# Softmax-weighted sums in two halves of the heads, with the first values product inside the second half

### What is the reference?

```python
p = jax.nn.softmax(logits, axis=-1).astype(v.dtype)
return jnp.einsum('bhqk,bqkhd->bqhd', p, vg)
...
merged = jax.nn.sigmoid(ga) * (y_a @ w_up_a[l]) + jax.nn.sigmoid(gb) * (y_b @ w_up_b[l])
h = h + merged @ w_out[l]
h = h + 0.5 * swiglu(rmsnorm(h, norm_ffn2[l]), ffn2_w_gate[l], ffn2_w_up[l], ffn2_w_down[l])
```

### Which lines change?

The DSA groups are split: for two halves of the heads (heads 0, 1, 4, 5, then 2, 3, 6, 7), each of the 8 feature tiles is summed with 256 columns, which are two runs of 128. The first values product (`values(0)`, `dv0`) stands after the first tile of the second half, the transposes of its result after the sixth, and `values(1)` at the end. The count that frees the "tokens" slot becomes that of all 24 groups.

```diff
...
 
             return x.rearrange("p (g j) t -> p g j t", g=2)
 
+        def pair_heads(x, half):
+
+            return x.rearrange("p (a b n) -> p a b n", a=2, b=2)[:, :, half, :]
+
         def sq_of(n, m):
 
             return sq[m % 2] if n or m < 2 or m >= 6 else (zg, sg, g2, actf)[m - 2]
...
 
 
         late_free = {"bias": (s["lm_ok"], TILES), "gla": (s["lg_first"], 1), "rows": (s["pt_mm"], TILES + 2),
-                     "tokens": (s["zt_mm"], 2 * KT), "values": (s["ring_used"], plain.index("gv1") + 1)}
+                     "tokens": (s["zt_mm"], 3 * KT), "values": (s["ring_used"], plain.index("gv1") + 1)}
 
         def ring_free(name):
 
...
                    .then_inc(s["gn_sq"], 1)
                 act.wait_ge(s["gn_sq"], j + 1)
             root(orms[:, :], ossq[:, :], s["gn_rms"])
-            for m in range(KT):
-                act.wait_ge(s["zt_mm"], KT + m + 1)
-                act.activation(zT[:, m, :], pb[:, m % 2, :], ACT.Copy).then_inc(s["zt_ok"], 1)
-                if m == 1:
-                    act.wait_ge(s["yat_mm"], 1)
-                    act.activation(halves(yaT[:, :].rearrange("p (k t) -> p k t", t=OWN)), by_token(3), ACT.Copy)\
-                       .then_inc(s["yaT_ok"], 1)
-
             def part_of(x, c):
 
                 return halves(x[:, :].rearrange("p (k t) -> p k t", t=OWN))[:, :, 2 * c:2 * c + 2, :]
...
             def cols(c):
                 return slice(c * PART, (c + 1) * PART)
 
-            for c in range(2):
+            def yb_out(c):
                 act.wait_ge(*ring_free(f"dv{c}"))
                 act.activation(ybtok[:, cols(c)], pb[:, YB_BANKS[c], 0:PART], ACT.Copy).then_inc(s["yb_ev"], 1)
-            for c in range(2):
+
+            def yb_T(c):
                 act.wait_ge(s["ybt_mm"], c + 1)
                 act.activation(part_of(ybT, c), by_token((6, 2)[c], 2), ACT.Copy).then_inc(s["ybT_ok"], 1)
+
+            for half in range(2):
+                for m in range(KT):
+                    act.wait_ge(s["zt_mm"], (half + 1) * KT + m + 1)
+                    act.activation(pair_heads(zT[:, m, :], half), pb[:, m % 2, 0:PART].rearrange("p (a n) -> p a n", a=2),
+                                   ACT.Copy).then_inc(s["zt_ok"], 1)
+                    if (half, m) == (0, 3):
+                        act.wait_ge(s["yat_mm"], 1)
+                        act.activation(halves(yaT[:, :].rearrange("p (k t) -> p k t", t=OWN)), by_token(3), ACT.Copy)\
+                           .then_inc(s["yaT_ok"], 1)
+                    if (half, m) == (1, 1):
+                        yb_out(0)
+            yb_T(0)
+            yb_out(1)
+            yb_T(1)
             for c in range(2):
                 act.wait_ge(s["mt_mm"], c + 1)
                 act.activation(part_of(mT, c), by_token((3, 2)[c], 2), ACT.Copy).then_inc(s["mT_ok"], 1)
...
             pe.wait_ge(s["ukeep_ok"], 1)
             own_part(GATE_BANKS[2], "gb1", lambda k: ukeep[:, k - KT // 2, :], BANK, 1)
 
-            def weighted(m, bank, cols):
-
-                n_out = cols.stop - cols.start
-                pe.matmul(pb[:, bank, 0:n_out], utok0[0:3 * STACK, m * P:(m + 1) * P], pT0[0:3 * STACK, cols],
+            def weighted(m, bank, rows, out):
+
+                pe.matmul(out(pb[:, bank, 0:PART]), utok0[0:3 * STACK, m * P:(m + 1) * P], rows(pT0[0:3 * STACK, :]),
                           start=True, stop=False)
                 for c, (t0, n) in enumerate(CHUNKS):
                     if c:
-                        mm = pe.matmul(pb[:, bank, 0:n_out], utok[0:n, c - 1, m * P:(m + 1) * P], pT[0:n, c - 1, cols],
+                        mm = pe.matmul(out(pb[:, bank, 0:PART]), utok[0:n, c - 1, m * P:(m + 1) * P], rows(pT[0:n, c - 1, :]),
                                        start=False, stop=c == len(CHUNKS) - 1)
                 mm.then_inc(s["zt_mm"], 1)
 
...
             for m in range(KT):
                 if m >= 2:
                     pe.wait_ge(s["zt_ok"], m - 1)
-                weighted(m, m % 2, slice(AH * OWN, ROWS))
+                weighted(m, m % 2, lambda x: x[:, AH * OWN:ROWS], lambda x: x)
 
             def gla_values(j):
                 if j == 0:
...
 
             pe.wait_ge(s["pt_ok"], 2 * (TILES + 2))
             pe.wait_ge(s["pl_ok"], TILES + 2)
-            for m in range(KT):
-                if m < 2:
-                    pe.wait_ge(s["zt_ok"], KT - 1 + m)
-                else:
-                    pe.wait_ge(s["zt_ok"], KT + m - 1)
-                weighted(m, m % 2, slice(0, AH * OWN))
-                if m == 0:
-                    pe.wait_ge(s["ya_ok"], 2)
-                    transposes(3, yatok, 4).then_inc(s["yat_mm"], 1)
-                if m == 2:
-                    pe.wait_ge(s["yaT_ok"], 1)
-                    own_product(4, ("ua0", "ua1"), lambda k: yaT[:, k * OWN:(k + 1) * OWN], BANK)
-
-
-            for j in range(4):
-                name = f"dv{j // 2}"
-                if j % 2 == 0:
-                    pe.wait_ge(*loaded(name))
-                for k in range(KT):
-                    if j == 0:
-                        pe.wait_ge(s["zt_ok"], KT + k + 1)
-                    for g in range(2):
-                        h = 4 * g + j
-                        c = (j % 2) * 2048 + (2 * k + g) * DH
-                        mm = pe.matmul(pb[g * OWN:(g + 1) * OWN, YB_BANKS[j // 2], (j % 2) * DH:(j % 2 + 1) * DH],
-                                       zT[:, k, h * OWN:(h + 1) * OWN], ring_at(name)[:, c:c + DH],
-                                       start=k == 0, stop=k == KT - 1)
-                if j % 2:
-                    mm.then_inc(s["ring_used"], 1)
-
-
+            def values(c):
+
+                name = f"dv{c}"
+                pe.wait_ge(*loaded(name))
+                for j in range(2):
+                    for k in range(KT):
+                        if j == 0:
+                            pe.wait_ge(s["zt_ok"], (c + 1) * KT + k + 1)
+                        for g in range(2):
+                            h = 4 * g + 2 * c + j
+                            o = j * 2048 + (2 * k + g) * DH
+                            mm = pe.matmul(pb[g * OWN:(g + 1) * OWN, YB_BANKS[c], j * DH:(j + 1) * DH],
+                                           zT[:, k, h * OWN:(h + 1) * OWN], ring_at(name)[:, o:o + DH],
+                                           start=k == 0, stop=k == KT - 1)
+                mm.then_inc(s["ring_used"], 1)
 
             def part_T(bank, src, c, ready, done):
 
...
                 for j in range(2):
                     mm = pe.transpose(pb[:, bank, j * P:(j + 1) * P], src[:, (2 * c + j) * P:(2 * c + j + 1) * P], ident[:, :])
                 mm.then_inc(s[done], 1)
+
+            for half in range(2):
+                for m in range(KT):
+                    pe.wait_ge(s["zt_ok"], (half + 1) * KT + m - 1)
+                    weighted(m, m % 2, lambda x: pair_heads(x[:, 0:AH * OWN], half),
+                             lambda x: x.rearrange("p (a n) -> p a n", a=2))
+                    if (half, m) == (0, 1):
+                        pe.wait_ge(s["ya_ok"], 2)
+                        transposes(3, yatok, 4).then_inc(s["yat_mm"], 1)
+                    if (half, m) == (0, 4):
+                        pe.wait_ge(s["yaT_ok"], 1)
+                        own_product(4, ("ua0", "ua1"), lambda k: yaT[:, k * OWN:(k + 1) * OWN], BANK)
+                    if (half, m) == (1, 0):
+                        values(0)
+                    if (half, m) == (1, 5):
+                        part_T(6, ybtok, 0, "yb_ev", "ybt_mm")
+            values(1)
 
             def part_mm(bank, pair, x, c, ks, ready=None):
 
...
                 return mm
 
             first, second = range(0, 4), range(4, 8)
-            for c in range(2):
-                part_T((6, 2)[c], ybtok, c, "yb_ev", "ybt_mm")
+            part_T(2, ybtok, 1, "yb_ev", "ybt_mm")
             ub, wo = ("ub0", "ub1"), ("wo0", "wo1")
             for name in ub:
                 pe.wait_ge(*loaded(name))
```

### What did one profiled run look like?

The page is one execution under the profiler, slowest core; times in us unless marked ns, Lnnn a source line. Parts: engine busy times, 40 slices in busy tenths (PEclk is TensorE's granted clock), DMA queues, the critical chain, the costliest instruction groups (busy, mean ns, idle before and its releaser), DMA issues. The chain is left out here.

```text
span 717.1 us, 11231 instructions; the slowest of 8 cores (707.6 to 717.1 us)
## 1 busy us (share of the span) xinstructions
PE 681.2 (95%) x4955; PEld 570.3 (80%) x4955; DVE 281.4 (39%) x345; ACT 206.6 (29%) x314; POOL 201.1 (28%) x140
## 2 busy tenths in 40 slices
PE   5699999999999999999999989989999999999875
PEld 4699999899999999999999988835666844753343
DVE  3863263265326423543354776294523000011101
ACT  4332322222222222222222634217635320111010
POOL 2532633543364245424542442010080000000000
PEclk8989999999999999999999999999999999999989
DMA  8233833842552233213421322456981798699992
GB/s 237 72 108 88 278 106 82 277 142 74 165 188 74 59 99 128 72 57 104 143 64 45 108 106 110 164 225 202 320 317 57 299 327 314 216 322 330 328 353 123
DMA packets 24503, 123.42 MB, mean 172 GB/s; under 512 B 2864, under 2 KB 5680, under 8 KB 19976
## 3 DMA queue, kind: packets, MB, share of 16 engines
q1 hardware_dynamic: 23344, 121.14, 51.4%
q10 hardware_dynamic: 1112, 1.57, 0.7%
HBM read 122.42 MB, written 0.28 MB: 171 GB/s over the span
## 5 line engine op out<-in xcount | busy, mean ns | idle before, releaser
L412 POOL TENSOR_TENSOR wl<-raw,wh 128x1024 fp32r<-128x1024 f32 (+2 forms) x96 | 175.3, 1829 | 263.5 <-ACT wh L470 263.5
L740 PE MATMUL pb<-xh,wh 128*128 128x264 f32 x784 | 163.3, 290 | 12.7 <-DVE xl L1189 10.9
L740 PE MATMUL pb<-xl,wh 128*128 128x264 f32 x784 | 161.6, 288 | 0.0
L740 PE MATMUL pb<-xh,wl 128*128 128x264 f32 x784 | 161.3, 287 | 0.0
L470 ACT ACTIVATE wh<-raw 128x1024 fp32r<-128x1024 f32 (+2 forms) x97 | 80.6, 831 | 263.5 <-PE pb L740 241.6
L740 PEld LDWEIGHTS pb<-xh,wh 128*128 128x128 f32 x784 | 124.0, 191 | 16.0 <-issue 7.9
L740 PEld LDWEIGHTS pb<-xl,wh 128*128 128x128 f32 x784 | 123.3, 191 | 0.0
L740 PEld LDWEIGHTS pb<-xh,wl 128*128 128x128 f32 x784 | 123.2, 191 | 0.0
L740 PE MATMUL pb<-ah,wh 128*128 128x264 f32 x352 | 71.8, 285 | 0.0
L740 PE MATMUL pb<-ah,wl 128*128 128x264 f32 x352 | 71.6, 285 | 0.0
L740 PE MATMUL pb<-al,wh 128*128 128x264 f32 x352 | 71.6, 285 | 0.0
(11 more groups left out here) (251 smaller groups left out, 613.1 us busy)
## 6 DMA issues: line engine op xcount, KB each, us to landing
ring<-in_w_own SPq DMA_DIRECT2D x20, 2048.0 KB, 12.5
raw<-in_w_up SPq DMA_DIRECT2D x44, 512.0 KB, 3.8
ring<-in_w_own SPq DMA_DIRECT2D x20, 512.0 KB, 5.4
raw<-in_w_down SPq DMA_DIRECT2D x32, 256.0 KB, 2.7
late_gla<-in_w_own SPq DMA_DIRECT2D x3, 2048.0 KB, 16.3
late_bias<-in_w_own SPq DMA_DIRECT2D x3, 2048.0 KB, 19.3
late_rows<-in_w_own SPq DMA_DIRECT2D x3, 2048.0 KB, 21.0
ring<-in_w_own SPq DMA_DIRECT2D x3, 1536.0 KB, 24.5
```

The lines of the kernel that those rows point to most:

```text
L412: pool.tensor_tensor(wl[:, g % SPLIT, 0:cols], raw[:, g % RAW, 0:cols], f(wh[:, g % SPLIT, 0:cols]), ALU.subtract).then_inc(s["w_lo"], 1)
L740: mm = pe.matmul(pb[:, b + i, 0:HALF], w, x[:, k, i * HALF:(i + 1) * HALF], start=k == 0 and n == 0, stop=k == kts - 1 and n == 2)
```

### How long did it take before?

| | us |
|---|---|
| median of 3 runs (lowest, highest) | 719.78 (719.17, 720.16) |
| the profiled execution, its time | 718.96 |
| its span, on the slowest core (core 4) | 717.1 |
| spans of the eight cores | 707.6 to 717.1 |
| PE busy | 681.2 (95%) |
| ACT busy | 206.6 (29%) |
| TensorE waits for weights in the last down projection (L1169) | 6.0 + 2.2 + 1.4 |

### What happened to the run time?

The edit cost 0.53% of the run time.

| | before | after |
|---|---|---|
| median of 6 runs, us | 718.88 | 722.65 |
| ratio after / before, 95% interval | | 1.0053 (1.0029 to 1.0078) |
| the profiled execution, us | 718.96 | 722.6 |
| its span on the slowest core, us | 717.1 (core 4) | 720.8 (core 5) |

The change costs 0.53%, which is 3.8 us of 718.88 (2.1 to 5.6).

A forecast was written before the change was run, and what follows sets the result against it. TensorE bounds the sums, the weight stream what follows, and its start sets the end: 0.24 + 3.7 + 0.4, less 0.2 for overlap, or 4.1 us later; 719.8 + 4.1 = 723.9 us, range 722.2 to 725.2.

The forecast's parts named there:

- the base: Time of the kernel before, to which the forecast added the delay: 719.8 us.
- What bounds the stage: Weighted sums: TensorE-bound; what follows is bound by the weight stream, which waits for them and would start 4.1 us later.
- the earlier release of the first values slot: DMA queue after the sums: worth nothing, since the slot's refill stands behind the "tokens" load in an in-order queue.
- sixteen short groups: Weighted sums: 16 groups of 256 columns at 1.85 us against 8 of 512 at 3.67 cost 0.24 us.
- the values product: First values product, now ahead of the last half groups: delays the freeing of the "tokens" slot by about 3.7 us.
- two transposes: Ahead of the last half group: 0.4 us, estimated as four matmul records at twice 3.71 / 64 us.
- overlap: Sum of the stream's delay: 0.2 us taken off for what overlaps.
- The gain on TensorE: Gap after the values products: an eviction and a copy taken off, some tenths, falling where weights are waited for anyway.
- What passes on: End of the kernel: the stream's whole 4.1 us later start was added to the kernel's time.

### Why was the prediction right?

**The forecast.** It was 719.8 + 4.1 = 723.9 us, slower, and the kernel took 722.65 us. Of the 1.25 us between them, 0.9 lie in the base: the time before, a median of three executions when the forecast was made, is 718.88 us over six. The rest is the slowdown, 3.8 us by the ratio for 4.1.

**What bounds the stage.** The prediction said that TensorE bounds the weighted sums, that the stream of weights bounds what follows, and that the stream waits for the sums. That held, and it is the main cause. The slot of the first of these loads lies over the token operand of the sums, so it is free only after the last sum; the change put 4.30 us of other work ahead of that last sum. With the order of all matmuls as before, and only this load held until the first values product was done (3.66 us), the kernel took 722.07 us against 718.61, 0.44% slower (0.32 to 0.56); the change itself cost 0.53% (0.29 to 0.78). Held for 7.15 us, the kernel was 0.84% slower (0.69 to 0.99).

**That the queue keeps its order.** The prediction said that the earlier release of the first values slot is worth nothing, because its refill stands behind the blocked load. In the changed kernel the slot is free 13.84 us before its refill is issued, and the refill goes out 0.38 us after the blocked load. Exchanging which of the two loads takes which slot (and so which slots the two later loads that reuse them take), with the order of the loads and all matmuls as they were, made the changed kernel 7.0 us faster, 715.35 us, and 0.45% faster than the kernel before (0.31 to 0.60). The Trainium skill, "DMA: Bandwidth & Descriptors", section "Anatomy of one DMA — SWDGE (gpsimd) path", says that a semaphore wait happens on the issuing sequencer before the transfer is dispatched. By that, a load whose slot is free waits with the one ahead of it. The section follows a load that GpSimd issues; the loads here are issued by SyncE, and for them the trace agrees, with those 13.84 us.

**The sum.** Forecast were 0.24 us for sixteen short groups, 3.7 for the values product, 0.4 for two transposes, less 0.2 for overlap: 4.1. Measured in the traces: 0.24, 3.65, and 0.41 for the rest (4.30 - 0.24 - 3.65): 4.30. The chain of the changed kernel shows what the rest is:

```profile
604.91 0.32 PE pb L1006
605.23 1.73 PE pb L1010 x8
606.95 0.12 PE pb L1006
...
614.35 0.22 PE pb L1068 x2
```

The two transposes (L1068) take 0.22 us. The first matmul of the group behind the values product (L1006) takes 0.32 instead of 0.12, which is 0.20 more and was not in the sum. So the 0.4 was met by luck: it counted four matmul records (0.46 us by its own working) for two transposes that leave two, and the surplus stood in for a term that was left out. The mis-sized term is the overlap, which was nothing. With the sums in halves and the values product put back behind them, the kernel took the time of before (ratio 0.9988, 0.9974 to 1.0002), so the short groups are not what made it slower.

**The gain on TensorE: this step missed.** The prediction took an eviction and a copy off the gap after the values products, some tenths. Before, the gap from the last values matmul to the next product was 0.91 us (620.45 to 621.36). After, it is 0.90 (621.94 to 622.84). The first half's eviction was never in this gap: in the kernel before ScalarE makes it (616.98) while TensorE runs the second values product.

```profile
616.76 3.66 PE L1061 MATMUL pb<-late_gla,zT 128*64 128x128 f32 x64
616.97 0.33 SPq L374 DMA_DIRECT2D ring<-in_w_own  x1
616.98 0.38 ACT L678 ACTIVATE wlr<-pb 128x256 f32<-128x256 f32 x1 [3.06 <-PE pb L1061]
```

The gap holds the second half's eviction and its two transposes, before as after. The chain of the kernel before:

```profile
620.47 0.39 ACT wlr L678
620.87 0.04 issue
620.91 0.44 PE pb L1073 x2
621.35 0.01 issue
621.36 5.40 PE pb L1084 x48
```

On the slowest cores TensorE in fact reaches that product 0.80 us later after the change (49.64 us against 48.84, counted from the load into the "rows" slot, which both kernels issue as the last GLA product begins). TensorE waits for weights later on, 9.5 us in the mean of the cores after and 9.3 before, which can take this up; no run measured it by itself.

**What passes on.** 4.30 us of delay gave 3.8 us by the ratio (2.1 to 5.6), 3.66 gave 3.2 (2.3 to 4.0). The prediction passed all of it on, and these intervals contain that; for 7.15 us the interval ends just short of it, at 7.1. Whether the last part of a long delay is made up stays open. The exchange of slots gave 7.0 us where one load of 2 MB at 330 GB/s is 6.4 (an estimate); each of the two ratios behind the 7.0 is known only to 1 us or more, so the 0.6 between them is no finding. The traces of single executions give 143.7 - 139.0 = 4.7 us in the mean of the cores, from the load into the "rows" slot to the output store; they scatter by some 2 us.

### What carries over to other kernels?

Before work is moved ahead in a stage that an engine fills, look at which buffers its last instruction frees and what waits for them: here TensorE waited for weights later on in either kernel (9.3 and 9.5 us), and the time went where a weight stream started 4.30 us later. In a queue that issues in order, a load with a free slot is worth something only if no blocked load stands ahead of it; giving the first load of the stream the slot that comes free first was worth 7.0 us here. If a stream runs without a gap to the end of the kernel, its first issue is the number to protect, and holding that one load alone tests it without touching the compute.

### What did the runs show of the hardware?

The rate of the stream seems to depend on the neighbour core. The DMA engines' rate in GB/s, kernel before, 40 slices of 3 us from 600 to 720 us, core 0:

```profile
GB/s 63 66 311 437 421 421 404 191 329 272 295 355 333 311 254 268 307 418 307 307 403 352 339 295 344 333 339 317 344 355 333 142 0 0 0 87 0 0 0 0
```

and core 1:

```profile
GB/s 421 407 232 0 0 284 311 360 333 317 311 303 309 319 336 344 339 350 295 287 381 340 291 365 325 322 328 306 322 328 339 377 437 426 218 0 0 0 87 0
```

Core 0 starts first and moves 404 to 437 GB/s for four slices, then mostly some 330. Core 1 starts some 9 us later, moves some 330, and has 437 and 426 in its last full slices, in which core 0 moves nothing. Cores 4 and 5 show the same: core 5, which starts first (606.14), moves 430 in the mean from 609 to 618 us, and core 4 has 437 and 431 in its last full slices. That the two cores of a pair share a memory is an inference from this pattern; the slices count from each core's own start, and how the starts lie to each other is not on record. The Trainium skill, "HBM Reference", section "Specifications (TRN2)", says that the two cores of a domain share its bandwidth, with about 425 GB/s for a core alone and about 358 each for two. The trace agrees in kind: 426 in the mean for core 0 from 609 to 618 us, and 326 and 325 for cores 0 and 1 from 625 to 690 us, less than the page's share.
